# Prompt heads and prompt compression of a sparse-attention layer in one stage

**Trace summary.** How to read it: one execution, slowest core, us unless ns; L and a number is a source line. 1 busy time by engine, 2 the same in 40 slices (tenths; PEclk the granted TensorE clock), 3 DMA queues, 4 the chain that set the end, 5 groups by cost and what they waited for, 6 DMA issues and landing times. The chain is left out here.

```text
span 4181.5 us, 83550 instructions
## 1 busy us (share of the span) xinstructions
PE 3802.0 (91%) x34068; PEld 3369.5 (81%) x34068; DVE 1668.6 (40%) x2522; ACT 1112.0 (27%) x1925; POOL 924.4 (22%) x763
## 2 busy tenths in 40 slices
PE   8889998799979959889999888999887999969999
PEld 7754786699978738869999848999886468759999
DVE  3677002333231175445332596332364820034332
ACT  3345112122210222122221243221233621212221
POOL 0324101233210005223331002331031420014330
PEclk9879999899989969879999988999996999979999
DMA  3310556422222110012222302223332035652222
GB/s 137 135 63 1 184 182 224 141 93 93 96 70 75 56 48 4 24 67 77 94 98 83 87 26 66 90 91 101 104 150 74 1 124 185 203 188 94 92 96 85
DMA packets 172594, 408.00 MB, mean 98 GB/s; under 512 B 38714, under 2 KB 88988, under 8 KB 171204
## 3 DMA queue, kind: packets, MB, share of 16 engines
q1 hardware_dynamic: 160772, 388.23, 27.9%
q0 software_dynamic: 4672, 10.08, 0.8%
q10 hardware_dynamic: 6912, 6.29, 0.5%
HBM read 387.89 MB, written 33.39 MB: 101 GB/s over the span
## 5 line engine op out<-in xcount | busy, mean ns | idle before, releaser
L273 PE MATMUL acc<-h_lo,nso_w_hi 128*128 128x260 f32 x1408 | 399.0, 283 | 0.0
L273 PE MATMUL acc<-h_hi,nso_w_lo 128*128 128x260 f32 x1408 | 397.8, 283 | 0.0
L273 PE MATMUL acc<-h_hi,nso_w_hi 128*128 128x260 f32 x1408 | 397.4, 282 | 0.0
L250 ACT ACTIVATE nso_w_hi<-nso_w_raw 128x1024 fp32r<-128x1024 f32 (+1 forms) x136 | 154.4, 1135 | 567.3 <-PE acc L273 564.3
L255 DVE TENSOR_TENSOR nso_w_lo<-nso_w_raw,nso_w_hi 128x1024 fp32r<-128x1024 f32 (+1 forms) x136 | 206.9, 1521 | 210.8 <-ACT nso_w_hi L250 209.7
L273 PE MATMUL acc<-h_hi,conv_w_lo 128*128 128x260 f32 x960 | 272.1, 283 | 12.7 <-DVE conv_w_lo L255 12.6
L273 PE MATMUL acc<-h_lo,conv_w_hi 128*128 128x260 f32 x960 | 272.9, 284 | 0.0
L273 PE MATMUL acc<-h_hi,conv_w_hi 128*128 128x260 f32 x960 | 271.7, 283 | 0.0
L273 PEld LDWEIGHTS acc<-h_hi,nso_w_lo 128*128 128x128 f32 x1408 | 265.8, 189 | 0.4 <-DVE h_lo L569 0.3
L273 PEld LDWEIGHTS acc<-h_hi,nso_w_hi 128*128 128x128 f32 x1408 | 265.4, 188 | 0.0
L273 PEld LDWEIGHTS acc<-h_lo,nso_w_hi 128*128 128x128 f32 x1408 | 264.5, 188 | 0.1
(11 more groups left out here) (506 smaller groups left out, 9861.1 us busy)
## 6 DMA issues: line engine op xcount, KB each, us to landing
slab<-in_cache_kT SPq DMA_DIRECT2D x128, 384.0 KB, 3.8
pages<-in_cache_kT SPq DMA_DIRECT2D x128, 384.0 KB, 3.8
nso_w_raw<-in_w_gu SPq DMA_DIRECT2D x88, 512.0 KB, 3.4
nso_w_raw<-in_w_down SPq DMA_DIRECT2D x32, 704.0 KB, 4.1
rwf_w_raw<-in_w_gu SPq DMA_DIRECT2D x44, 512.0 KB, 3.4
conv_w_raw<-in_w_gu SPq DMA_DIRECT2D x44, 512.0 KB, 3.3
out_win_sample<-in_cache_win SPq DMA_DIRECT2D x2, 8176.0 KB
slab<-in_cache_v SPq DMA_DIRECT2D x96, 128.0 KB, 3.1
```

What stands on the lines that cost most here:

```text
L250: act.activation(self.hi[u][:, 0:kn, 0:width], self.raw[u][:, 0:kn, 0:width], ACT.Copy).then_inc(self.hi_ready.sem, 1)
L273: mm = pe.matmul(out[:, a, 0:HALF], w[u][:, k, :], h[:, k0 + k, cols], start=(first and k == 0 and i == 0), stop=(last and k == kn - 1 and ...
```

**Timings so far.**

| what | value |
|---|---|
| time, median of 3 runs (lowest to highest) | 4177.39 us (4176.37 to 4180.26) |
| the profiled execution: its own time, its span | 4183.18 us, 4181.5 us |
| TensorE busy over the span | 3802.0 us, 91% |
| VectorE, ScalarE, GpSimd busy | 1668.6, 1112.0, 924.4 us |
| layer 0: heads stage, first rotary starts | 159.63 us |
| layer 0: compression stage, first product starts | 186.29 us |
| layer 0: attention to compressed keys, first product starts | 224.36 us |
| layer 0: causal attention, first product starts | 249.84 us |

**Task.**

```python
def compress(rows, pe, w1, w2, k_gain):
    ...
    seg = rows.reshape(B, n_seg, CMP_STRIDE, 2, N_KV_HEADS, HEAD_DIM)
    w1r = w1.reshape(2, CMP_RATIO, CMP_STRIDE, HEAD_DIM, CMP_HIDDEN)
    part = jnp.einsum('bnlsgd,srldf->bnrsgf', seg, w1r)
    hid = jnp.einsum('sld,sldf->sf', pe, w1)[:, None, :]
    for r in range(CMP_RATIO):
        hid = hid + part[:, r:r + n_cmp, r]
    out = jnp.einsum('bcsgf,sfd->bcsgd', jax.nn.silu(hid), w2)
    return rmsnorm(out[:, :, 0], k_gain), out[:, :, 1]
...
def nsa_prompt(h, w_in, q_norm, k_norm, cmp_pe, cmp_w1, cmp_w2, w_out):
    B, T, _ = h.shape
    q, q_rope, gates, rows, wrows = nsa_project(h, jnp.arange(T), w_in, q_norm, k_norm)
    kc, vc = compress(rows[:, :, :2], cmp_pe, cmp_w1, cmp_w2, k_norm[0])
    ...
```

**Patch.** The bodies of `nsa_heads` and `nsa_compress_prompt` become one stage, with the instructions of both interleaved on each engine; `nsa_compress_prompt` is gone. The prompt's rows that the compression reads back are stored in `nsa_project`. The segments of four groups lie side by side on 128 partitions, so that 16 turns of 128x128 take the place of 64 of 32x128. The embedding sum is formed by eight products of 4x512, whose diagonal blocks are then gathered by eight products with four rows each, in place of 32 products with one column. The heads' turns rotate over three pairs of banks in place of four.

```diff
@@ -1773,6 +1773,7 @@
...
+    cmp_done = (V_CMP + KVW - 1) // PW
...
             sync.dma_start(io["win_sample"][j, :, 0:SEQ - 1], io["cache_win"][j, :, 1:SEQ]).then_inc(stored.sem, 16)
+            for i, t in enumerate(order):
+                if t < NT:
+                    sync.wait_ge(done.sem, done.at(NTT * cmp_done + i + 1))
+                    sync.dma_start(io["rows_prompt"][j, P * t:P * t + P, 0:2 * KVW], proj[:, t, K_CMP:K_CMP + 2 * KVW]
+                                   ).then_inc(stored.sem, 16)
             sync.wait_ge(loaded.sem, loaded.at(16 * len(cmp_in)))
-            sync.wait_ge(stored.sem, stored.at(16))
+            sync.wait_ge(stored.sem, stored.at(16 * (NT + 1)))
...
-def nsa_heads(core, j, proj, qnT, qrT, kT, qblk, oT, tables):
+def nsa_heads(core, j, proj, qnT, qrT, kT, qblk, oT, tables, w1, w2, pe_emb, bias, g0, kcT, vc):
...
+        seg = sb("seg", [NG * NSEG_P, 2, SEG, HD])
+        hflat = core.hT[:].rearrange("p k t -> p (k t)")
+        segT = hflat[:, 0:2048].rearrange("p (s l g n) -> p s l g n", s=2, l=8, g=NG)
+        ckd = hflat[0:NC_P, 2048:2048 + 2 * KVW].rearrange("p (g e d) -> p g e d", g=NG, e=2)
+        csq = hflat[0:NC_P, 2560:2560 + KVW].rearrange("p (g d) -> p g d", g=NG)
+        brow = hflat[0:4, 2816:2816 + 1024].rearrange("p (s n) -> p s n", s=2)
+        hid = sb("hid", [P, 2, NG, NC_P])
+        kn = sb("kn", [NC_P, NG, HD])
+        ss = sb("ss", [NC_P, NG])
...
+        def load_segments(eng, s):
+
+            for g in range(NG):
+                eng.dma_start(seg[NSEG_P * g:NSEG_P * (g + 1), s], io["rows_prompt"][j].rearrange("(n l) c -> n l c", l=SEG)
+                              [:, :, (s * NG + g) * HD:(s * NG + g + 1) * HD]).then_inc(seg_in[s].sem, 16)
+
         @block.sync
         def _(sync):
+            load_segments(sync, 0)
             for t in range(NTT):
                 n = rows_of(t)
                 rows = io["rows_prompt"][j, P * t:P * t + P] if t < NT else io["rows_sample"][j]
-                for at, col, width in ((0, K_CMP, 2 * KVW), (2 * KVW, K_SLC, KVW), (3 * KVW, V_SLC, KVW)):
-                    sync.dma_start(rows[:, at:at + width], proj[0:n, t, col:col + width]).then_inc(stored.sem, 16)
+                for at_, col, width in ((0, K_CMP, 2 * KVW), (2 * KVW, K_SLC, KVW), (3 * KVW, V_SLC, KVW)):
+                    if t == NT or col != K_CMP:
+                        sync.dma_start(rows[:, at_:at_ + width], proj[0:n, t, col:col + width]).then_inc(stored.sem, 16)
                 win = io["win_prompt"][j, P * t:P * t + P] if t < NT else io["win_sample"][j, :, SEQ - 1]
...
 
         @block.tensor
         def _(pe):
-            for t in range(NT):
+
+            def heads(t):
+
                 pe.wait_ge(sg["rope"].sem, sg["rope"].at(t + 1))
                 for i in range(3):
                     n = 3 * t + i
-                    if n >= 4:
-                        pe.wait_ge(sg["tr_done"].sem, sg["tr_done"].at(n - 3))
+                    if n >= 3:
+                        pe.wait_ge(sg["tr_done"].sem, sg["tr_done"].at(n - 2))
                     for c in range(8):
                         if i == 0:
                             src = proj[:, t, c * P:(c + 1) * P]
@@ -2056,9 +2088,58 @@
 
                             pe.wait_ge(sg["kd"].sem, sg["kd"].at(2 * t + 2))
                             src = kd[t % 2][:, c]
-                        mm = pe.transpose(bank[:, 2 * (n % 4) + c // 4, (c % 4) * P:(c % 4 + 1) * P], src,
+                        mm = pe.transpose(bank[:, 2 * (n % 3) + c // 4, (c % 4) * P:(c % 4 + 1) * P], src,
                                           core.ident[:, :])
                     mm.then_inc(sg["tr"].sem, 1)
+
+            def segments(s):
+
+                pe.wait_ge(seg_in[s].sem, seg_in[s].at(16 * NG))
+                for u in range(2):
+                    if s == 0:
+                        pe.wait_ge(*at("b_done", u + 1))
+                    else:
+                        pe.wait_ge(*at("seg_done", u + 1))
+                    for lp in range(4 * u, 4 * u + 4):
+                        mm = pe.transpose(bank[:, 6 + u, (lp % 4) * P:(lp % 4 + 1) * P], seg[:, s, 2 * lp:2 * lp + 2, :],
+                                          core.ident[:, :])
+                    mm.then_inc(cp["seg"].sem, 1)
+
+            for s in range(2):
+                for i in range(0, CMP_LP, 4):
+                    mm = pe.matmul(bank[0:4, 6 + s, :], pe_emb[:, s, i:i + 4], w1[:, s, i:i + 4, :],
+                                   start=(i == 0), stop=(i == CMP_LP - 4))
+                mm.then_inc(cp["b"].sem, 1)
+            segments(0)
+            heads(0)
+            segments(1)
+            heads(1)
+            pe.wait_ge(*at("seg_done", 4))
+            for s in range(2):
+                for r in range(4):
+                    mm = pe.matmul(bank[:, 7, 128 + s:129 + s], brow[:, s, r * P:(r + 1) * P], core.ident[0:4, r:r + 1],
+                                   start=(r == 0), stop=(r == 3))
+            mm.then_inc(cp["b"].sem, 1)
+            for s in range(2):
+                if s == 1:
+                    pe.wait_ge(*at("b_done", 3))
+                for i in range(CMP_LP):
+                    r, lp = i // 8, i % 8
+                    mm = pe.matmul(bank[:, 6 + s, 0:NG * NC_P], w1[:, s, i, :], segT[:, s, lp, :, r:r + NC_P],
+                                   start=(i == 0), stop=(i == CMP_LP - 1))
+                mm.then_inc(cp["h"].sem, 1)
+            heads(2)
+            for s in range(2):
+                pe.wait_ge(*at("h_done", s + 1))
+                for g in range(NG):
+                    mm = pe.matmul(bank[0:NC_P, 6 + s, 256 + g * HD:256 + (g + 1) * HD], hid[:, s, g, :], w2[:, s, :],
+                                   start=True, stop=True)
+                mm.then_inc(cp["o"].sem, 1)
+            heads(3)
+            pe.wait_ge(*at("kn", 1))
+            for g in range(NG):
+                mm = pe.transpose(bank[:, 6, g * NC_P:(g + 1) * NC_P], ckd[:, g], core.ident[0:NC_P, 0:NC_P])
+            mm.then_inc(cp["t"].sem, 1)
 
...
         @block.scalar
         def _(act):
-            for t in range(NT):
-                copies(act, t)
+
+            def copies(t):
+                tok = slice(P * t, P * t + P)
+                for i, dst in enumerate((qnT[:, :, tok], qrT[:, :, tok], kT[:, :, tok])):
+                    n = 3 * t + i
+                    b = 2 * (n % 3)
+                    act.wait_ge(sg["tr"].sem, sg["tr"].at(n + 1))
+                    act.activation(dst, bank[:, b:b + 2, :].rearrange("p a (h t) -> p (a h) t", t=P), ACT.Copy
+                                   ).then_inc(sg["tr_done"].sem, 1)
+
+            def segments(s):
+                for u in range(2):
+                    act.wait_ge(*at("seg", 2 * s + u + 1))
+                    act.activation(segT[:, s, 4 * u:4 * u + 4].rearrange("p l g n -> p (l g n)"), bank[:, 6 + u, :], ACT.Copy
+                                   ).then_inc(cp["seg_done"].sem, 1)
+
+            load_segments(act, 1)
+            for s in range(2):
+                act.wait_ge(*at("b", s + 1))
+                act.activation(brow[:, s, :], bank[0:4, 6 + s, :], ACT.Copy).then_inc(cp["b_done"].sem, 1)
+            segments(0)
+            copies(0)
+            segments(1)
+            copies(1)
+            act.wait_ge(*at("b", 3))
+            act.activation(bias[:, :], bank[:, 7, 128:130], ACT.Copy).then_inc(cp["b_done"].sem, 1)
+            act.wait_ge(*at("b_done", 3))
+            for s in range(2):
+                act.wait_ge(*at("h", s + 1))
+                act.activation(hid[:, s].rearrange("p g n -> p (g n)"), bank[:, 6 + s, 0:NG * NC_P], ACT.Silu,
+                               bias=bias[:, s:s + 1]).then_inc(cp["h_done"].sem, 1)
+            copies(2)
+            act.wait_ge(*at("o", 1))
+            act.activation(csq, bank[0:NC_P, 6, 256:512].rearrange("p (g d) -> p g d", d=HD), ACT.Square
+                           ).then_inc(cp["sq"].sem, 1)
+            act.wait_ge(*at("o", 2))
+            act.activation(vc[:], bank[0:NC_P, 7, 256:512].rearrange("p (g d) -> p g d", d=HD), ACT.Copy
+                           ).then_inc(cp["v_done"].sem, 1)
+            copies(3)
+            act.wait_ge(*at("ss", 1))
+            act.activation(ss[:], ss[:], ACT.Sqrt, bias=core.col("eps_rms")[0:NC_P], scale=1.0 / HD
+                           ).then_inc(cp["rt"].sem, 1)
+            act.wait_ge(*at("t", 1))
+            act.activation(kcT[:].rearrange("p g n -> p (g n)"), bank[:, 6, 0:NG * NC_P], ACT.Copy
+                           ).then_inc(cp["t_done"].sem, 1)
             for i in range(2):
                 act.wait_ge(sg["tr"].sem, sg["tr"].at(3 * NT + i + 1))
...
@@ -2127,127 +2243,28 @@
                 ins = dve.tensor_tensor(out, out, tmp[0:n], ALU.add)
                 ins.then_inc(sg["rope"].sem, 1)
                 dve.wait_ge(sg["rope"].sem, sg["rope"].at(t + 1))
+
+            for t in range(NTT):
```

(83 more changed lines are left out.)

**Effect.** Change in run time: -1.2%.

The kernel takes 4125.1 us (median of four runs, 4119.6 to 4130.8) against 4176.9 us of the kernel before in the same comparison: the ratio is 0.9881, with a 95% interval from 0.9869 to 0.9893, and the gain 51.8 us. The profiled execution took 4119.6 us itself and has a span of 4117.9 us.

The account below looks back on a forecast made before the run. TensorE's work was taken to bound the merged stage: its terms end near 192 us, a 9 us tail starts the successor near 202 instead of 224.36 us. About 22 us per layer, 44 in all, gives 4,134 us, between 4,119 and 4,152.

Parts of the forecast that it names:

- The main cause: Layers 0 and 3, heads and compression merged: TensorE's work is what counts; gain about 22 us per layer, 44 us in all.
- the hidden products: Compression's products on TensorE, 10.29 us before; forecast at 7 to 10 us, taken as 8, in the merged stage.
- The wait for the rotary: Heads' stage, layer 0: TensorE waits 13.17 us for VectorE's rotary before the first turn; half the wide products fit inside.
- The wide products: Merged stage: eight products of 512 columns, 7 us or 14 us at the low clock, taken as 9.5 us.
- TensorE's sum: Layer 0, merged stage: wide products, segment turns, heads, bias sums, hidden products and outputs together end near 192 us.
- the products that gather the embedding sum: Merged stage on TensorE: forecast as bias sums of 1 us.
- The tail: After TensorE's sum: last copies, root with its table, scaling, turns and sample's queries, 9 us until the successor starts.
- The way to a slower kernel: Moved megabyte queues behind the 8 MB window copy, low clock holds: some 4,219 us; slower by over 0.2% with 0.03.
- The mean clock of 0.61: Compression in the kernel before: mean granted clock read as 0.61, between the two levels.

**Why the prediction was right.**

The forecast, faster by some 43 us at 4134 us, held: the kernel took 4125.1 us, 51.8 us less than before.

- **The main cause** was put as the merge of the two stages, with TensorE's work as what counts in the one stage. The runs bear it out. With the one stage alone, and the old products and turns in it, the kernel took 4139.8 us against 4175.6 us; with the new products and turns but two stages, 4158.1 us. So the one stage is worth some 33 to 36 of the 52 us, and the cheaper work the other 15 to 17.5 us. In layer 0 the one stage alone takes 11.6 us of idle time from TensorE: 7.5 us of waits for the rotary inside the stage, 3.2 us of waiting for GpSimd's copies of the sample's queries, and smaller ones. It also takes 5.2 us of busy time, 3.0 us of them from the hidden products, the same 64 records at a granted clock of 1.00 instead of 0.71.
- **The wait for the rotary** was read as 13.17 us. Of these, 7.9 us lie before the stage begins and are still there after the change, so only 5.3 us before the first turn were there to be filled. The forecast's sum wasn't hurt, since it counts from the stage's beginning.
- **The wide products** were taken as 9.5 us, from 0.45 us per product of 256 columns and some time at the low clock. They took 9.6 us in layer 0, of which 5.55 us at a mean granted clock of 0.53 and the rest at 1.00.
- **TensorE's sum** was to end near 192 us, 32.5 us after the stage's beginning. The last of the heads' turns ended at 191.1 us, 32.6 us after a beginning that came 1.1 us earlier than before. That the sum is so exact is partly luck: the products that gather the embedding sum were taken as 1 us and took 1.9 us, the hidden products were taken as 8 us and took 7.4 us.
- **The tail** was the term that was mis-sized: 9 us were forecast from there to the successor's first product, and it took 7.3 us. The sums of squares were formed at 190.3 us, under the last copies, and the sample's query turns ran beside the copy of the compressed keys. The forecast also added 192 and 9 us up to 202 us instead of 201 us. These two account for the 2.4 us by which the stretch of layer 0 shrank beyond the forecast (24.8 us for 22.4 us). In layer 3 it shrank by 26.6 us. There the granted clock was 0.95, where it was 0.88 in layer 0, the wide products took 8.4 us for 9.6 us, and the tail 6.5 us for 7.3 us.
- **The way to a slower kernel**, a late megabyte and a low clock throughout, didn't come about; no run shows the 25 us of late loads that it was priced with. The merged stage began at 158.5 us, not later than the 159.6 us of before, and in layer 0 the segments were loaded while TensorE was at the wide products: the first turns followed them at once. The mean clock of 0.61 that the forecast gave for the compression was read over a window that took in 6.6 us of its successor; the compression alone has 0.63.

The Trainium skill, in "TensorE: Matmul & The Clock Gate", section "What's actually happening", says that TensorE is held at 1.2 GHz by default and that activity releases it to 2.4 GHz. The two levels are in this trace (0.50 and 1.00). Being recorded as busy did not release it, though: in the kernel before, the one-column products kept TensorE busy for 13.75 of 13.75 us at 0.50.

**What to carry to other kernels.**

Look for a stage in which the costliest engine waits for another, and for independent work of that engine in the stage behind it: here two stages of 27 and 38 us, in which TensorE was idle for 17 us, became one of 40 us with 5 us idle. When you read a wait before a stage's first instruction, take off what lies before the stage's beginning: of 13.2 us, 5.3 us could be filled here. What the pair costs is then mostly that engine's busy time, so price the merge by idle time taken away, and the cheaper instructions by busy time taken away. In this case the two, each measured alone, added up to 24.5 of 24.8 us in one layer and to 23.5 of 26.6 us in the other. Read the granted clock of each stretch before pricing TensorE's work, because the same 64 records cost 10.3 us in one place and 7.4 us in the other.

**What the runs showed of the hardware.**

TensorE was recorded as busy without a gap and stayed at its low level: 32 products with one moving column (64 records, 13.8 us) ran at a granted clock of 0.50 to their end, in the two stages and in the one. In the two stages, the 64 turns of 32x128 behind them stayed there too (7.0 us at 0.50). Put in the same place in the one stage, eight products with 512 moving columns were at 1.00 after 5.55 us in layer 0; in layer 3 they took 8.4 us in all instead of 9.6 us. The runs don't tell what in the products makes the difference.

The clock also moved where nothing was changed: the recurrence of layer 1 took 236.7 us at 0.85 in one profiled execution and 226.2 us at 0.89 in another. A single pair of profiles would have put the gain at 63.6 us.
